# Longer rows for the streamed operands of a two-layer decoder trunk: 640 words in place of 528

## The chip, the cores and the metric

The kernel runs on one core of a Trainium2 chip. The metric is the device time of one execution in microseconds (us), measured over several executions and given as their median. Beside it stands one profiled execution, whose trace lists every instruction of the five engines: TensorE (PE, with its weight loads as PEld), VectorE (DVE), ScalarE (ACT), GpSimd (POOL) and SyncE (SP, which here only issues DMAs).

## The reference

A trunk of two layers works on 528 tokens (16 learned ones and 512 of the input) of width 1024. Everything is in float32.

```python
h = concat([meta, x])                                   # 528 x 1024
# layer 0
proj = h @ w_in_ab                                      # 1024 -> 512 + 3 * 512
a_out = s5_mixer(u, ...); b_out = stick_breaking_attention(q, k, v)
h = layer_norm(ALPHA * h + concat([a_out, b_out]) @ w_out_ab, ...)
h = layer_norm(ALPHA * h + square(relu(h @ w_up + b_up)) @ w_down + b_down, ...)   # 1024 -> 4096 -> 1024
# layer 1
q, f_pre, i_in, g = split(h @ w_in_c, 4)                # 1024 -> 4 * 1024
h = layer_norm(ALPHA * h + hgrn2_mixer(q, f_pre, i_in, g, ...) @ w_out_c, ...)
h = layer_norm(ALPHA * h + square(relu(h @ w_up + b_up)) @ w_down + b_down, ...)
return h[16:]
```

## The kernel before

**Layout.** Activations lie transposed: channels on the 128 partitions, in `KC` = 8 rows of 128 channels, and the 528 tokens (`L`) along each row. So `h` is `[128, 8, 528]`. A float32 product is made of three products of a shorter format (`fp32r`): an activation is kept as a high part and a low part (`hh` and `hl`, for the hidden layer of the MLP `hidh` and `hidl`, for the outputs of the HGRN heads `mh` and `ml`), a weight as `wh` and `wl`.

**The stages.** `STAGES` lists them in the order in which they run: `uqk`, `v` (projections of layer 0), then the state-space and attention part, `glu`, `out_ab`, `up00`, `down00`, `up01`, `down01` (the MLP in two halves), four times `f`, `q`, `i` (projections of layer 1, with the HGRN heads between their products), `g`, `out_c`, and `up10` to `down11`. Each engine has its own list of instructions, written out by hand; semaphores order them against each other, and no scheduler stands between.

**The products.** Weights come in slots of 2048 words per partition, three of them in a ring: a DMA brings `raw`, ACT makes `wh` (line 1056), POOL subtracts for `wl` (line 491). The inner loop is `products` (line 637 is its matmul). For one output tile of 128 channels it walks the rows `kc` of the activations, 8 of them (16 for the hidden layer). For every row it loads a block of 128 weights and streams the row's tokens, three times:

```python
lh, ll = wh[:, c % RING, w0:w0 + P], wl[:, c % RING, w0:w0 + P]
todo = [(lh, rh), (lh, rl), (ll, rh)]
for k, (lhs, rhs) in enumerate(todo):
    for b, a, z_ in spans(name):
        mm = pe.matmul(pb[:, bank + b, 0:z_ - a], lhs, rhs[:, a:z_], ...)
```

`spans` is one piece of the tokens 16 to 527 (512 columns) in the stages named in `TOK` (`q0` to `q3`, `g`, `out_c`, and the MLP of layer 1), and two halves of 264 columns in all others. The text below calls the products of one row a **row group**: six matmuls of 264 columns, or three of 512. In the stages `v` and `i` (lines 695 to 697) the two operands change places: the tokens are the block that is loaded, and the weights are streamed.

**Places in SBUF.** Buffers are laid down one after the other per partition, in the order of the source; a buffer that is closed gives its place to the next. The first tensor, `h`, begins at byte 16512, which is 128 past a multiple of 512. A row of 528 words is 2112 bytes, 64 more than a multiple of 512, so in `hh`, `hl`, `hidh`, `hidl`, `mh` and `ml` each row begins 64 bytes further than the one before, counted from a multiple of 256 or of 512. The text calls the start byte of a streamed piece, modulo 256, its **remainder**. The weights' slots and the blocks in them are multiples of 512 bytes, so every block has the remainder of the slots' base.

**Other buffers that the change touches.** `sqs` holds sums of squares: in the layer norms (ACT line 1263, POOL line 507) and in the HGRN heads (ACT line 1314). `kd` holds the keys of the eight heads (DVE line 1837, read on PE by `keys`, lines 927 to 932), `qd` the queries. `on` holds the output of each head: DVE's `finish` uses it as scratch and writes it (line 1880), `gate` reads it (line 1896).

Of the kernel before, what the change touches and what calls it, by code (L numbers as in the profile page):

```python
# [7 lines left out]
F32 = mybir.dt.float32  # L8
F32R = mybir.dt.float32r
I32 = mybir.dt.int32  # L10

P = 128
D = 1024
KC = D // P
SEQ, NMETA = 512, 16
L = SEQ + NMETA
LH = L // 2
LPAD = 640
ALPHA = 4.0 ** 0.25
LN_EPS = 1e-5  # L20
RMS_EPS = 1e-6
# [76 lines left out]
def trunk(nc, x, meta, w_in_ab, s5_lam_re, s5_lam_im, s5_log_dt, s5_b_re, s5_b_im, s5_c_re, s5_c_im,  # L98
          s5_d, s5_w_glu, s5_b_glu, w_out_ab, w_in_c, hgrn_gamma, hgrn_norm_g, w_out_c,
          ln_mix_g, ln_mix_b, mlp_w_up, mlp_b_up, mlp_w_down, mlp_b_down, ln_mlp_g, ln_mlp_b, out):  # L100
    with ExitStack() as ctx:
        def sb(name, shape, dt=F32, where=ctx):
            return where.enter_context(nc.sbuf_tensor(name, shape, dt))
# [12 lines left out]
        cm = sb("cm", [P, 2, 2, 4, 5, 32], F32, mi)  # L116
        ss = sb("ss", [P, 2, 2, 4, NCH + 1], F32, mi)
        mi.close()
        hh = sb("hh", [P, KC, L], F32R)
        hl = sb("hl", [P, KC, L], F32R)  # L120
        sqs = sb("sqs", [P, L])
        wh = sb("wh", [P, RING, SLOT], F32R)
        raw_home = ExitStack()
        raw = sb("raw", [P, RING, SLOT], F32, raw_home)
# [41 lines left out]
        qs = sb("qs", [P, L], F32, m0b)  # L166
        ks = sb("ks", [P, LPAD], F32, m0b)
        vs = sb("vs", [P, NBLK, P], F32, m0b)
# [3 lines left out]
        w_att = sb("w_att", [P, 2, 512], F32, m0b)  # L172
        m0b.close()
        m0.close()

        def carve(src, at, shape):
            n = 1
            for k in shape:
                n *= k
            names = [f"a{k}" for k in range(len(shape))]  # L180
            return src[:, at:at + n].rearrange(f"p ({' '.join(names)}) -> p {' '.join(names)}", **dict(zip(names, shape)))
# [6 lines left out]
        m1 = ExitStack()  # L188
        v1 = sb("v1", [P, NBLK, D], F32, m1)
        m1k = ExitStack()  # L190
        kd = sb("kd", [P, 8, L], F32, m1k)
        qd = sb("qd", [P, 8, L], F32, m1k)
        m1k.close()
        mh = sb("mh", [P, 8, L], F32R, m1)
        ml = sb("ml", [P, 8, L], F32R, m1)
        on = sb("on", [P, 8, L], F32, m1)
        elast = sb("elast", [P, 8, HGC], F32, m1)
        sg = sb("sg", [P, L], F32, m1)
        bc = sb("bc", [P, L], F32, m1)
# [11 lines left out]

        m2 = ExitStack()
        hidh = sb("hidh", [P, 16, L], F32R, m2)
        hidl = sb("hidl", [P, 16, L], F32R, m2)
        m2.close()
        m3 = ExitStack()
        o_tok = sb("o_tok", [P, 4, D], F32, m3)
# [33 lines left out]
        def flat(name, ap):  # L252

            return ap[:, NMETA:L] if name in TOK else ap
# [231 lines left out]
        def _(pool):  # L486
# [75 lines left out]
            pool.memset(vis[:, :], 1.0).then_inc(att_consts, 1)  # L562
            pool.memset(ks[:, L:LPAD], 0.0).then_inc(att_consts, 1)
            pool.wait_ge(att_consts, 4)
# [838 lines left out]
        def _(dve):  # L1403
            me = Chain(dve, dve_self)
            TT, TS, STT = dve.tensor_tensor, dve.tensor_scalar, dve.scalar_tensor_tensor
            def wait_tile(name, t):

                dve.wait_ge(*emptied(name, t))
# [297 lines left out]
            def residual(name):  # L1706

                _, _, t0, tiles = STAGES[name]
                for t in range(tiles):
                    hm = flat(name, h[:, t, :])  # L1710
                    wait_tile(name, t)
                    STT(hm, hm, ALPHA, flat(name, tmp[:, (t0 + t) % 2, :]), ALU.mult, ALU.add).then_inc(tmp_free, 1)  # L1712

# [87 lines left out]
            def mlp(layer):  # L1801
                hidden(f"up{layer}0")
                residual(f"down{layer}0")
                hidden(f"up{layer}1")
                layer_norm(2 * layer + 1, 1.0, cols_b[:, 39 + 8 * layer:40 + 8 * layer])

            layer_norm(0, ALPHA)
            mlp(0)
# [66 lines left out]
            def finish(i):  # L1875

                dve.wait_ge(ms_out, i + 1)
                inv_sqrt(rg[:, 16:L], sg[:, 16:L], on[:, i, 16:L], sg[:, 16:L], i + 3)
                dve.wait_ge(o_out, 2 * i + 2)
                TT(on[:, i, 16:L], sg[:, 16:L], total[:, 16:L], ALU.mult).then_inc(normed, 1)  # L1880
# [44 lines left out]
            for n in range(8):  # L1925
# [11 lines left out]
                if n == 4:  # L1937
                    take_ms(7)
                    finish(7)
            layer_norm(2, ALPHA)  # L1940
            mlp(1)
# [28 lines left out]
```

## Time and profile before

| | |
|---|---|
| median of 3 runs (lowest, highest) | 1576.85 us (1576.85, 1576.99) |
| the profiled execution | 1577.32 us |
| its span, first to last instruction | 1575.6 us |
| PE busy | 1424.1 us (90%) |
| DVE, ACT, POOL busy | 754.2, 542.6, 605.7 us |
| matmuls of line 637 | 6624 |

The span is what the trace covers; the profiled execution is 1.7 us longer than it, and 0.5 us above the median.
### The profile page before, as it was taken

The page shows a single profiled execution, that of the slowest core. Times are in us where ns is not written, and L with a number is a line of the kernel's source. Part 1 is how long each engine was busy: PE and PEld are TensorE (multiplying, and loading weights), DVE is VectorE, ACT ScalarE, POOL GpSimd, SP SyncE. Part 2 cuts the span into 40 slices and gives each one's busy share as a digit, 9 for nine tenths or more (in the row PEclk, how much of TensorE's full clock was granted, in tenths as well). Part 3 has the DMA queues.
Part 4 walks back from the last instruction along what each step waited for, and adds up shares of the span by engine and source line. Part 5 has one row for each costly group of instructions (what it writes and reads, how often), then busy time and mean ns, then how long its engine had stood idle before and what let it go on. Part 6 is the DMA issues. An engine that isn't in the chain of part 4 may idle for free.

```text
span 1575.6 us, 20067 instructions
## 1 busy us (share of the span) xinstructions
PE 1424.1 (90%) x8518; PEld 1233.2 (78%) x8518; DVE 754.2 (48%) x1123; ACT 542.6 (34%) x794; POOL 605.7 (38%) x233
## 2 busy tenths in 40 slices
PE   6977539997979999999997999999888999999996
PEld 5977524446969999999996888988766888888874
DVE  6994995444574400243135358566457420144134
ACT  3253415554352212222135334325434322232222
POOL 2424513321553443443454323223465344444450
PEclk9988867779989999999998999999999999999997
DMA  5311000000212332323321212111221333232321
GB/s 159 107 54 54 1 1 0 1 1 27 81 54 81 106 83 81 107 81 87 102 81 54 69 39 81 54 54 54 80 81 54 100 88 106 82 108 80 107 54 53
DMA packets 142041, 108.15 MB, mean 69 GB/s; under 512 B 8096, under 2 KB 139376, under 8 KB 141952
## 3 DMA queue, kind: packets, MB, share of 16 engines
q1 hardware_dynamic: 141552, 106.77, 22.9%
q8 instruction: 67, 1.10, 0.3%
q14 instruction: 22, 0.18, 0.0%
q10 hardware_dynamic: 400, 0.11, 0.0%
HBM read 104.77 MB, written 2.10 MB: 68 GB/s over the span
## 4 chain that ended last, share of the span: by engine, by line
PE 77%; DVE 13%; ACT 5%; issue 2%; POOL 2%; DMA 1%; SPq 0%; DVEq 0%; POOLq 0%; ACTq 0%
PE pb L637 59%; PE pb L862 2%; PE pb L695 2%; DVE uqk L1596 2%; PE pb L696 2%; PE pb L697 2%; PE pb L960 2%; DVE h L1784 2%; PE pb L881 2%; PE pb L851 1%; PE pb L705 1%; DVE h L1770 1%; PE pb L866 1%; POOL sqs L507 1%; DVE h L1755 1%
## 5 line engine op out<-in xcount | busy, mean ns | idle before, releaser
L491 POOL TENSOR_TENSOR wl<-raw,wh 128x2048 fp32r<-128x2048 f32 x97 | 455.4, 4696 | 700.0 <-ACT wh L1056 700.0
L637 PE MATMUL pb<-hh,wh 128*128 128x264 f32 (+1 forms) x1376 | 364.9, 324 | 29.8 <-ACT hh L1270 19.5
L637 PE MATMUL pb<-hh,wl 128*128 128x264 f32 (+1 forms) x1376 | 358.9, 320 | 0.0
L637 PE MATMUL pb<-hl,wh 128*128 128x264 f32 (+1 forms) x1376 | 353.7, 319 | 0.6 <-POOL hl L523 0.6
L637 PEld LDWEIGHTS pb<-hh,wh 128*128 128x128 f32 x1376 | 232.3, 193 | 54.3 <-issue 25.9
L637 PEld LDWEIGHTS pb<-hh,wl 128*128 128x128 f32 x1376 | 231.3, 193 | 16.9
L637 PEld LDWEIGHTS pb<-hl,wh 128*128 128x128 f32 x1376 | 227.9, 191 | 18.6 <-POOL hl L523 1.2
L637 PE MATMUL pb<-hidh,wh 128*128 128x264 f32 (+1 forms) x768 | 206.0, 322 | 3.1 <-POOL wl L491 3.1
L637 PE MATMUL pb<-hidl,wh 128*128 128x264 f32 (+1 forms) x768 | 205.7, 322 | 0.0
L637 PE MATMUL pb<-hidh,wl 128*128 128x264 f32 (+1 forms) x768 | 205.1, 321 | 0.0
L1056 ACT ACTIVATE wh<-raw 128x2048 fp32r<-128x2048 f32 x97 | 184.9, 1906 | 1.5 <-DMA raw<-in_w_in_c 1.4
L1795 DVE TENSOR_TENSOR tmq<-tmp 128x528 f32<-128x528 f32 (+1 forms) x64 | 65.0, 1016 | 196.1 <-ACT tmp L1211 196.1
L637 PEld LDWEIGHTS pb<-hidh,wh 128*128 128x128 f32 x768 | 127.9, 188 | 15.8 <-POOL wl L491 3.7
L637 PEld LDWEIGHTS pb<-hidl,wh 128*128 128x128 f32 x768 | 127.4, 188 | 11.7 <-issue 0.5
L637 PEld LDWEIGHTS pb<-hidh,wl 128*128 128x128 f32 x768 | 127.5, 188 | 10.9
L1211 ACT ACTIVATE tmp<-pb,cols_a 128x528 f32<-128x528 f32 (+1 forms) x64 | 44.3, 695 | 251.8 <-PE pb L637 251.8
L1712 DVE SCALAR_TENSOR_TENSOR h<-h,tmp 128x528 f32<-128x528 f32 (+1 forms) x16 | 11.2, 700 | 168.7 <-ACT tmp L1210 168.7
L1210 ACT ACTIVATE tmp<-pb 128x528 f32<-128x528 f32 (+1 forms) x30 | 18.1, 602 | 189.7 <-PE pb L637 189.6
L695 PE MATMUL pb<-wh,hh 128*128 128x256 f32 (+1 forms) x240 | 71.0, 296 | 13.6 <-ACT v L1113 10.6
L696 PE MATMUL pb<-wl,hh 128*128 128x256 f32 (+1 forms) x240 | 69.3, 289 | 0.0
L697 PE MATMUL pb<-wh,hl 128*128 128x256 f32 (+1 forms) x240 | 69.3, 289 | 0.0
L1733 DVE SCALAR_TENSOR_TENSOR h<-h,tmp 128x528 f32<-128x528 f32 (+1 forms) x16 | 11.9, 745 | 114.1 <-ACT tmp L1211 80.2
(344 smaller groups left out, 1908.1 us busy)
## 6 DMA issues: line engine op xcount, KB each, us to landing
raw<-in_mlp_w_up SPq DMA_DIRECT2D x32, 1024.0 KB, 5.4
raw<-in_mlp_w_down SPq DMA_DIRECT2D x32, 1024.0 KB, 5.6
raw<-in_w_in_c SPq DMA_DIRECT2D x16, 1024.0 KB, 5.4
raw<-in_w_in_ab SPq DMA_DIRECT2D x8, 1024.0 KB, 5.9
raw<-in_w_out_ab SPq DMA_DIRECT2D x4, 1024.0 KB, 4.8
raw<-in_w_out_c SPq DMA_DIRECT2D x4, 1024.0 KB, 4.9
x_tok<-in_x SPq DMA_DIRECT2D x2, 1024.0 KB, 8.7
out_h<-o_tok SPq DMA_DIRECT2D x4, 512.0 KB, 3.1
```

The source lines that it names most:

```text
L491: pool.tensor_tensor(wl[:, c % RING, :], raw[:, c % RING, :], wh[:, c % RING, :].bitcast(F32), ALU.subtract).then_inc(w_lo, 1)
L637: mm = pe.matmul(pb[:, bank + b, 0:z_ - a], lhs, rhs[:, a:z_], start=first and hi and k == 0, stop=last and k == len(todo) - 1)
L695: pe.matmul(o, hh[:, kc, a:a + rows], wh[:, c % RING, w], start=kc == 0, stop=False)
L696: pe.matmul(o, hh[:, kc, a:a + rows], wl[:, c % RING, w], start=False, stop=False)
L697: mm = pe.matmul(o, hl[:, kc, a:a + rows], wh[:, c % RING, w], start=False, stop=kc == KC - 1)
L862: mm = pe.matmul(pb[:, u, 0:UW[u]], ntri[:, :], sp[:, n % 2, 0:UW[u]], start=False, stop=u == 0, skip_group_check=True)
L881: mm = pe.matmul(pb[64 * hd:64 * hd + 64, 5 + hd, UQ[u] - 16:512], vs[:, b, 64 * hd:64 * hd + 64], w_att[:, n % 2, 0:c], start=u == 0, sto ...
L960: mm = pe.matmul(pb[:, 5, a:a + 64], d1[:, :, c - 1], qd[:, i, NMETA + a:NMETA + a + 64], start=False, stop=c == HGC - 1, skip_group_check ...
L1056: act.activation(wh[:, c % RING, :], raw[:, c % RING, :], ACT.Copy).then_inc(w_hi, 1)
L1211: return act.activation(cols(name, tmp[:, par, :]), o, func, bias=bias(t))
L1596: ins = STT(ut[:, :, t], ut[:, :, t], cols_b[ps, 52 + q:53 + q], pb[32 * t:32 * t + 32, y_bank(q) + p // 2, (p % 2) * NCH:(p % 2 + 1) * NC ...
L1795: me.step(TT(a, r, r, ALU.mult))
```

## The change

Rows of `hh`, `hl`, `kd`, `qd`, `mh`, `ml`, `hidh` and `hidl` become 640 words long: 112 unused words (`LEAD`), then the 528 tokens. All rows of a buffer then have the same remainder. `on` is no longer a buffer: the name stands for `kd`. `sqs` moves to behind the buffers of layer 0. All indices in the rest of the program stay as they were.

```diff
 LPAD = 640
+LEAD = 112
@@
-        hh = sb("hh", [P, KC, L], F32R)
-        hl = sb("hl", [P, KC, L], F32R)
-        sqs = sb("sqs", [P, L])
+        hh = sb("hh", [P, KC, LEAD + L], F32R)[:, :, LEAD:]
+        hl = sb("hl", [P, KC, LEAD + L], F32R)[:, :, LEAD:]
         wh = sb("wh", [P, RING, SLOT], F32R)
@@
         m0b.close()
         m0.close()
+        sqs = sb("sqs", [P, L])
@@
         m1k = ExitStack()
-        kd = sb("kd", [P, 8, L], F32, m1k)
-        qd = sb("qd", [P, 8, L], F32, m1k)
+        kd = sb("kd", [P, 8, LEAD + L], F32, m1k)[:, :, LEAD:]
+        qd = sb("qd", [P, 8, LEAD + L], F32, m1k)[:, :, LEAD:]
         m1k.close()
-        mh = sb("mh", [P, 8, L], F32R, m1)
-        ml = sb("ml", [P, 8, L], F32R, m1)
-        on = sb("on", [P, 8, L], F32, m1)
+        mh = sb("mh", [P, 8, LEAD + L], F32R, m1)[:, :, LEAD:]
+        ml = sb("ml", [P, 8, LEAD + L], F32R, m1)[:, :, LEAD:]
+        on = kd
@@
         m2 = ExitStack()
-        hidh = sb("hidh", [P, 16, L], F32R, m2)
-        hidl = sb("hidl", [P, 16, L], F32R, m2)
+        hidh = sb("hidh", [P, 16, LEAD + L], F32R, m2)[:, :, LEAD:]
+        hidl = sb("hidl", [P, 16, LEAD + L], F32R, m2)[:, :, LEAD:]
```

On all five engines the built program has the same instructions in the same order, with the same shapes and waits; apart from line numbers only start bytes and row steps of operands differ. The start bytes, from the built programs, with the remainder modulo 512 in brackets:

| operand | before | after |
|---|---|---|
| base of `hh`, `hl` | 33408 (128), 50304 (128) | 33408 (128), 53888 (128) |
| their first token, of row `kc` | (128 + 64 kc) | (64) |
| their token 16 | (192 + 64 kc) | (128) |
| base of `wh`, `wl`, of every block | 69312 (192), 93888 (192) | 74368 (128), 98944 (128) |
| base of `hidh`, `hidl` | 131776 (192), 165568 (192) | 138944 (192), 179904 (192) |
| their first token, of row `kc` | (192 + 64 kc) | (128) |
| their token 16 | (256 + 64 kc) | (192) |
| token 16 of `mh`, `ml` | (256 + 64 kc) | (192) |
| `sqs` | 67200 | 136832 |
| end of the last buffer | 228384 | 225824 |

So after the change the tokens 16 and on begin at a multiple of 512 bytes counted from the buffer's own base, and 128 or 192 bytes past one in SBUF itself.

## Rows read from the trace of the kernel before

**Rows 1.** The page: span, busy times, and the granted clock by slice.

```profile
span 1575.6 us, 20067 instructions
PE 1424.1 (90%) x8518; PEld 1233.2 (78%) x8518; DVE 754.2 (48%) x1123; ACT 542.6 (34%) x794; POOL 605.7 (38%) x233
PEclk9988867779989999999998999999999999999997
```

**Rows 2.** The chain that ended last, its two longest pieces: start, length, what, count.

```profile
464.43 323.44 PE pb L637 x2646
...
1200.92 306.74 PE pb L637 x1323
```

**Rows 3.** Stretches of 100 us inside these pieces: busy us (instructions), clock, DMA share.

```profile
500.00:600.00 100.00, 100.00 (x820) 100.00 (x819) 23.52 (x31) 24.94 (x22) 41.23 (x9) 1.00 0.34 95
1300.00:1400.00 100.00, 100.00 (x433) 81.07 (x432) 17.15 (x22) 23.87 (x21) 41.80 (x9) 1.00 0.33 95
```

**Rows 4.** Groups by shape, line 637: busy us, mean ns, idle before.

```profile
L637 PE MATMUL pb<-hh,wh 128*128 128x264 f32 x992 | 207.4, 291 | 20.8 <-ACT hh L1270 13.1 <-DVE hl L1704 6.9 <-ACT tmp L1211 0.6
L637 PE MATMUL pb<-hh,wh 128*128 128x512 f32 x384 | 157.5, 410 | 9.0 <-ACT hh L1270 6.4 <-DVE tmp L1824 1.9 <-ACT tmp L1211 0.6
L637 PE MATMUL pb<-hidh,wh 128*128 128x264 f32 x512 | 104.6, 285 | 1.4 <-POOL wl L491 1.4
L637 PE MATMUL pb<-hidh,wh 128*128 128x512 f32 x256 | 101.4, 396 | 1.7 <-POOL wl L491 1.7
L637 PE MATMUL pb<-mh,wh 128*128 128x512 f32 x64 | 26.7, 418 | 4.0 <-ACT tmp L1361 3.9
```

**Rows 5.** PE's timeline in `up00`, one tile: first lines of its eight row groups.

```profile
470.38 0.41 PE L637 MATMUL pb<-hh,wh 128*128 128x264 f32 x2
...
471.11 0.41 PE L637 MATMUL pb<-hh,wh 128*128 128x264 f32 x2
...
471.84 0.41 PE L637 MATMUL pb<-hh,wh 128*128 128x264 f32 x2
...
472.58 0.41 PE L637 MATMUL pb<-hh,wh 128*128 128x264 f32 x2
...
473.32 0.40 PE L637 MATMUL pb<-hh,wh 128*128 128x264 f32 x2
...
474.05 0.41 PE L637 MATMUL pb<-hh,wh 128*128 128x264 f32 x2
...
474.77 0.41 PE L637 MATMUL pb<-hh,wh 128*128 128x264 f32 x2
...
475.51 0.41 PE L637 MATMUL pb<-hh,wh 128*128 128x264 f32 x2
...
476.25 0.41 PE L637 MATMUL pb<-hh,wh 128*128 128x264 f32 x2
```

**Rows 6.** PE's timeline in `down10`, rows 0 to 3 of a tile.

```profile
1345.55 0.40 PE L637 MATMUL pb<-hidh,wh 128*128 128x512 f32 x1
...
1346.25 0.40 PE L637 MATMUL pb<-hidh,wh 128*128 128x512 f32 x1
...
1346.95 0.39 PE L637 MATMUL pb<-hidh,wh 128*128 128x512 f32 x1
...
1347.64 0.39 PE L637 MATMUL pb<-hidh,wh 128*128 128x512 f32 x1
...
1348.33 0.40 PE L637 MATMUL pb<-hidh,wh 128*128 128x512 f32 x1
```

**Rows 7.** DVE by line: ns min/median/max, first and last start, forms.

```profile
L1799 DVE TENSOR_TENSOR hidl<-tmq,hidh x64: 691/700/709, 465.7 to 1459.1; 128x528 fp32r<-128x528 f32 x32, 128x512 fp32r<-128x512 f32 x32
L1837 DVE TENSOR_TENSOR kd<-tmp,tmq x8: 707/708/709, 862.7 to 1026.4; 128x528 f32<-128x528 f32 x8
```

**Rows 8.** Timelines of POOL and DVE in the layer norm of `out_ab`.

```profile
429.22 4.58 POOL L491 TENSOR_TENSOR wl<-raw,wh 128x2048 fp32r<-128x2048 f32 x1 [0.48 <-ACT wh L1056]
...
429.73 4.63 DVE L1755 TENSOR_TENSOR h<-h,tmp 128x528 f32<-128x528 f32 x1 [2.23 <-ACT tmp L1210]
```

## The prediction

> **What bounds the kernel now.** I read the page first. PE is busy for 1424.1 of 1575.6 us; the other engines for half of the span or less [rows 1]. A busy PE need not be the bound, so next the chain that ended last: 323.44 us of it from 464.43 on are 2646 matmuls of line 637 without a break, and 306.74 us from 1200.92 on another 1323 [rows 2]. Inside these pieces the clock is granted at 1.00, which is 2.4 GHz, and POOL and DMA are busy for 0.41 and 0.34 of the time or less [rows 3]: nothing is late for PE there. The time is that of a stream of matmuls, and a change of layout can act on it by the cost of one matmul, or on the rest by the waits between engines.
>
> What a matmul costs in the stream: 323.44 / 2646 = 122.2 ns for 264 columns, 306.74 / 1323 = 231.9 ns for 512 [rows 2]. At 2.4 columns per ns the columns alone would be 110.0 and 213.3 ns, so there are 12 and 18 ns on top. A row group is then 733 ns on average (six of 264), or 696 ns (three of 512).
>
> Does the place of a row matter now? The eight row groups of one tile of `up00` start at 470.38, 471.11 and so on to 476.25: they last 0.73, 0.73, 0.74, 0.74, 0.73, 0.72, 0.74, 0.74 us [rows 5]. The tile begins with row 0, whose remainder (start modulo 256) is 128, and each row adds 64. So remainders 0 and 64 go with 0.74, remainder 128 with 0.73, 192 with 0.73 and 0.72. In `down10`, rows 0 to 3 with remainders 0, 64, 128, 192 last 0.70, 0.70, 0.69, 0.69 us [rows 6]. The view resolves 10 ns, so each is good to some 5 ns. There is a swing of about 1%, and its period is four rows, that is 256 bytes. Nothing sets the start on a multiple of 512 apart: in the tile of `up00`, row 6 starts on one, and its 0.74 is also what row 2, on an odd multiple of 256, takes.
>
> **The change, part by part.**
>
> *Instructions.* None is added, removed or moved; only start bytes differ. So there are no new waits and no queue is passed. Sharing `kd` with `on` is the one edit that could need order: DVE's `finish` writes a head's row after `head_output` and `mean_squares`, which follow by data from the products that read the row's keys, and `mh`, which is written still later, lay over `kd` before too. `sqs` has the same readers and writers at another place. Both cost nothing, with no work needed to cover them.
>
> *DVE, ACT, POOL.* Line 1799 writes `hidl` rows at four remainders and takes between 691 and 709 ns in all 64 cases, line 1837 writes the eight rows of `kd` in 707 to 709 ns [rows 7]. Those engines don't feel the place of a row. Cost 0, bounded by the spread of line 1837 at 2 ns for each of some hundreds of instructions, of which few are on the path: under 0.5 us.
>
> *PE.* Now all rows of a buffer have one remainder, and it isn't 0: in the stages of 264 columns 64 for `hh` and `hl` (their second half 96) and 128 for the hidden rows; in those of 512 columns 128 for `hh` and `hl`, 192 for the hidden rows and for `mh` and `ml`. The weight blocks go from 192 to 128. The row groups [rows 4]: with 264 columns 992 / 2 = 496 on `hh` and 512 / 2 = 256 on the hidden rows; with 512 columns 384 on `hh`, 256 on the hidden rows, 64 on `mh`. The trace has no stream in which the remainder stays the same, so what the swing becomes has to be bounded, by three readings of the same rows.
>
> Reading A, the start shifts. A group's length here is from its first start to the next group's, and the next group always lies 64 bytes further. If a place makes a row's first columns come earlier or later, and the rate of the stream is the same, then the groups are long and short by turns and the mean is untouched. With one remainder for all, each group takes the mean. The sum is 0.
>
> Reading B, the streamed row's own place sets the group's length. Against means of 734 and 695.6 ns: `hh` at 64 takes 0.74, +6 ns x 496 = +3.0 us; hidden rows at 128, 0.73, -4 ns x 256 = -1.0; `hh` of 512 columns at 128, 0.69, -5.6 ns x 384 = -2.2; the 320 others at 192, 0.69, -1.8. Sum -2.0 us; with half a step of the view on the groups, from about -5 to +3.
>
> Reading C, the distance between streamed row and weight block counts, because both are read at once. Before, the blocks stood at 192 for every row, so remainder 192 was distance 0. After: `hh` of 264 columns at distance 192, as remainder 128 before, 0.73, -4 ns x 496 = -2.0 us; hidden rows at distance 0, as 192 before, 0.725, -9 ns x 256 = -2.3; `hh` of 512 columns at distance 0, 0.69, -2.2; the 320 others at distance 64, as 0 before, 0.70, +4.4 ns x 320 = +1.4. Sum -5.1 us.
>
> The outer bounds: all groups at the dearest length seen, +6 ns x 752 + 4.4 ns x 704 = +7.6 us; all at the cheapest, -9 ns x 752 - 5.6 ns x 704 = -10.7 us. The stages `v` and `i`, with 720 matmuls against 6624, have the same question and are inside these bounds.
>
> On this the Trainium skill says that nothing should depend on place at all: its page "SBUF — State Buffer", section "Who interferes with whom", gives PE two independent read ports, one for the streamed operand and one for the weight load, and holds that PE waits on nobody. "TensorE: Matmul & The Clock Gate", in the part on 56 ns, has a warm matmul at its columns by 2.4 GHz plus about 2.5 ns, 215.8 ns for 512. By these pages the sum would be 0, for another reason than reading A. The trace doesn't agree: it has 231.9 ns, and groups that differ by 10 ns with the place of the row.
>
> *The sum.* I take reading A, 0 us. For it speaks that short follows long at a regular beat. Against B and C: each fits the rows as well, but they pull in different directions for the same stages, and none has a row of its own. The profiled time stays 1577.3 us (1575.6 and the 1.7 around it), which is 0.5 above the median; the sum is 0, so the median stays 1576.8 us.
>
> **The rivals.**
>
> *Faster, by the distance to the weights (reading C).* About -5 us, 1571.8 us, somewhat less if the rounded 0.725 and 0.69 flatter it. For it: both operands come out of the same memory while the stream runs, and before no row had a constant distance. Against it: the best remainder, 192, may as well be a property of the row alone. Chance 0.24.
>
> *Slower, by a lock between POOL and DVE.* In the layer norm of `out_ab`, POOL starts a 4.58 us `wl` at 429.22, and DVE's addition at 429.73 takes 4.63 us until it is over; free, such an addition takes some 0.7 us [rows 7, 8]. This is on the path, since PE waits for the norm. If PE's pace shifts so that one more DVE instruction of a norm comes behind such a `wl`, it costs 4.63 - 0.70 = +3.9 us, 1580.7 us. It decides where DVE comes less than 0.51 us (429.73 - 429.22) on the other side of POOL's start. Against it: both are released by the same tile of PE, and a norm's last tile shifts by ten ns a group, well under that margin. Chance 0.10. The opposite, a lock that goes away, is as large: 0.04.
>
> *Place alone (reading B).* -2 us, 1574.8 us, with ends on both sides. Chance 0.12.
>
> *The change doesn't do what it says.* This is certain in one respect: no token begins at a multiple of 512 in SBUF. If a multiple of 512 had been worth something, nothing of it would come; the rows show no such worth, so this gives 0 us and joins reading A.
>
> *One remainder fixes a bad beat.* If the short groups are paid for by what went before them, a constant place might hold every group at the dearest length: up to +7.6 us, 1584.4 us. Chance 0.06; its mirror image is in the bound of -10.7 us.
>
> **How the numbers follow.** A change of this kernel can be told from none at about 0.2%, 3.2 us. Reading A holds 0.44: the likeliest, 1576.8 us, its own range 1575 to 1578.5 us. Faster by over 0.2%, under 1573.7 us: nearly all of C, the low end of B and the lost lock, 0.22 + 0.03 + 0.04 = 0.29. Slower, over 1580.0 us: the lock, the bad beat and the top end of B, 0.10 + 0.06 + 0.02 = 0.18. The same: 0.53. The range reaches down past C to 1571 us and up past the lock to 1581.5 us; outside are the ends of the outer bounds.
>
> **What the profile after would show.** The two long pieces of the chain should again hold 2646 and 1323 matmuls of line 637. Under A they last 323 and 307 us, and each row group 0.73 and 0.70 us, now without the swing. Under B the stages on `hh` with 264 columns show 0.74 throughout and those on hidden rows 0.73; under C 0.73 and 0.72 or 0.73, and with 512 columns 0.69 on `hh` but 0.70 on hidden rows. DVE's lines 1799 and 1837 should keep their 700 and 708 ns, and the 4.6 us additions in the norms their number. What would make the prediction wrong is a rate of the stream, not a shift of its starts, that depends on where a row lies.

## The result and the profile after

The changed kernel takes 1564.73 us (median of 11 runs, 1559.08 to 1575.08), the kernel before beside it 1577.08 us (11 runs, 1575.62 to 1591.1). The ratio is 0.9915, 95% interval [0.9887, 0.9943]: 0.85% faster, below the range that was given.

The page of the changed kernel, line for line with [rows 1]; its own execution took 1574.94 us, one of the longest of the eleven.

```profile
span 1573.2 us, 20067 instructions
PE 1419.7 (90%) x8518; PEld 1227.9 (78%) x8518; DVE 756.5 (48%) x1123; ACT 543.0 (35%) x794; POOL 604.2 (38%) x233
PEclk9988857777989999999999999999999999999997
```

The span is only 2.4 us shorter. But the two long pieces of the chain (start, length, what, count), which answer to [rows 2], are another matter. Line numbers are one higher than before.

```profile
469.28 317.81 PE pb L638 x2646
...
1203.94 301.60 PE pb L638 x1323
```

The same matmuls now take 5.6 and 5.1 us less, 120.1 and 228.0 ns each against 122.2 and 231.9. The timeline of PE shows how: three first lines of row groups in `up00` (264 columns, from 480.89 on), three in `up10` on `hh` (512 columns, from 1216.30 on), three in `down10` on the hidden rows.

```profile
480.89 0.40 PE L638 MATMUL pb<-hh,wh 128*128 128x264 f32 x2
...
481.61 0.40 PE L638 MATMUL pb<-hh,wh 128*128 128x264 f32 x2
...
482.33 0.40 PE L638 MATMUL pb<-hh,wh 128*128 128x264 f32 x2
...
1216.30 0.39 PE L638 MATMUL pb<-hh,wh 128*128 128x512 f32 x1
...
1216.98 0.39 PE L638 MATMUL pb<-hh,wh 128*128 128x512 f32 x1
...
1217.66 0.39 PE L638 MATMUL pb<-hh,wh 128*128 128x512 f32 x1
...
1346.16 0.39 PE L638 MATMUL pb<-hidh,wh 128*128 128x512 f32 x1
...
1346.85 0.39 PE L638 MATMUL pb<-hidh,wh 128*128 128x512 f32 x1
...
1347.53 0.39 PE L638 MATMUL pb<-hidh,wh 128*128 128x512 f32 x1
```

Every group of 264 columns lasts 0.72 us, where [rows 5] had 0.72 to 0.74; with 512 columns it is 0.68 on `hh` and 0.69 or 0.68 on the hidden rows, where [rows 6] had 0.69 and 0.70. The swing of before is gone, and no constant remainder took the mean: all lie at or under the shortest group of before. (Below what this view resolves a small beat is left: in `up00` and `up01` the groups last 718 and 722 ns by turns.) Taken over all row groups that no wait interrupts, from first start to next first start (250 to 435 groups of each kind), the lengths are 720.1 ns on `hh` and 720.2 on the hidden rows with 264 columns, 681.2 and 686.8 ns with 512. In the kernel before the means were 732.8 ns on `hh` and 733.7 on the hidden rows with 264 columns, 695.6 and 695.1 with 512. DVE's lines 1800 and 1838 (1799 and 1837 before) have 700 and 709 ns as medians, as [rows 7] had 700 and 708.

What the streams gain doesn't show in this one span because another part took longer: the attention part, from the last product of `v` to the first of `glu`, 232.9 us against 226.9. Why, is in the granted clock. In the stretch from 332 to 366 us of the attention (busy us of each engine, then clock) the profile of before has

```profile
332.00:366.00 34.00, 29.91 (x88) 14.47 (x86) 15.53 (x49) 19.21 (x49) 8.45 (x8) 0.80 0.00 1
```

In the changed kernel the same stretch, with two stretches of the streams under it that answer to [rows 3]:

```profile
332.00:366.00 34.00, 33.60 (x68) 15.38 (x66) 13.04 (x42) 15.70 (x37) 5.96 (x5) 0.50 0.00 0
...
500.00:600.00 100.00, 100.00 (x836) 100.00 (x835) 25.72 (x34) 25.02 (x22) 38.59 (x9) 1.00 0.33 93
1300.00:1400.00 100.00, 100.00 (x440) 82.25 (x439) 17.46 (x22) 23.88 (x21) 41.79 (x9) 1.00 0.33 95
```

The attention ran there at the lower level, 0.50 or 1.2 GHz, PE was busy for nearly all of it, and 20 matmuls fewer fell into the stretch. In the streams the clock is at 1.00 as before, and 836 and 440 matmuls stand for 820 and 433.

The runs of both kernels order themselves by this clock. The changed kernel takes 1559.08 and 1563.61 us at a mean clock of 0.938 and 1574.94 at 0.928; the kernel before, in the 26 runs beside the first four experiments, 1575.04 and 1576.94 us at 0.938 and 1590.88 to 1591.64 at 0.928. At equal clock the change is worth some 15 us at 0.938 (means of the two runs each, 1576.0 - 1561.3) and 16 at 0.928, where the changed kernel has one run.

### The profile page after: what moved, and what is told of

Read it like the earlier page. It is cut to its first block, busy times and chain, and to the rows that moved or that the text cites. A ratio compares the mean times of both kernels' runs of the same rounds, so it can differ in the third digit from the quotient of the medians.

```text
span 1573.2 us, 20067 instructions
## 1 busy us (share of the span) xinstructions
PE 1419.7 (90%) x8518; PEld 1227.9 (78%) x8518; DVE 756.5 (48%) x1123; ACT 543.0 (35%) x794; POOL 604.2 (38%) x233
## 4 chain that ended last, share of the span: by engine, by line
PE 75%; DVE 15%; ACT 5%; issue 2%; POOL 2%; DMA 0%; DVEq 0%; SPq 0%; POOLq 0%; ACTq 0%
PE pb L638 56%; PE pb L863 2%; DVE h L1785 2%; PE pb L696 2%; PE pb L697 2%; PE pb L698 2%; DVE uqk L1597 2%; PE pb L882 2%; PE pb L852 2%; PE pb L706 1%; DVE h L1771 1%; PE pb L961 1%; PE pb L867 1%; POOL sqs L508 1%; DVE h L1756 1%
## 5 line engine op out<-in xcount | busy, mean ns | idle before, releaser
L638 PE MATMUL pb<-hh,wh 128*128 128x264 f32 (+1 forms) x1376 | 361.7, 322 | 30.0 <-ACT hh L1271 19.5
L638 PE MATMUL pb<-hh,wl 128*128 128x264 f32 (+1 forms) x1376 | 354.9, 317 | 0.0
L638 PE MATMUL pb<-hl,wh 128*128 128x264 f32 (+1 forms) x1376 | 349.0, 315 | 0.9 <-POOL hl L524 0.9
```

## The experiments

The question was what a constant remainder changes: the step from row to row (the remainder differs from that of the group before; the step theory), the place of the streamed row, the place of the weight block, or the distance between the two. Lengths of row groups are means as above; "distance" is row minus weight block, modulo 256, and with 264 columns that of the first half, since the second begins 32 bytes further.

**Weights alone.** `e1_old_rows_w128`, on the kernel before:

```diff
+        pad = sb("pad", [P, 112])
         wh = sb("wh", [P, RING, SLOT], F32R)
```

> The kernel before with one thing of the change: 112 unused words ahead of the weight buffers, so that every weight block lies at remainder 128 as after the change, while the rows keep their 528 words and go on by 64 bytes each. Step theory (a row group costs more when its remainder differs from that of the group before): nothing is gained, row groups of 733 and 695 ns on average as before, the two long streams 323 and 307 us, time within 0.2% of the kernel before. Weight-place theory (the move of the weight blocks from 192 to 128 did it): groups of 720 and 681 to 687 ns, streams 318 and 302 us, about 0.8% faster.

1583.08 us, ratio 1.0002 [0.9974, 1.003]. The two long pieces:

```profile
464.24 323.98 PE pb L638 x2646
...
1207.38 306.75 PE pb L638 x1323
```

Nothing is gained, so the move of the weights alone is not the cause. But the swing moved with them on `hh`, whose rows stayed where they were: the longest groups of 264 columns, some 739 ns on average, are now on rows at remainder 0 in place of 64, the shortest of 512, 690 ns, at 128 in place of 192. The row's own place doesn't decide; the distance does, since both moves keep it.

**Long rows, old place of the weights.** `e2_long_rows_w192`, on the changed kernel (the second pad holds what follows at its remainder):

```diff
+        pad = sb("pad", [P, 16])
         wh = sb("wh", [P, RING, SLOT], F32R)
@@
         sqs = sb("sqs", [P, L])
+        pad2 = sb("pad2", [P, 112])
```

> The changed kernel with 16 unused words ahead of the weight buffers and 112 behind the sums of squares: weight blocks at 192 as before the change, all streamed rows where the change put them. Step theory: streams of 318 and 302 us stay. Distance theory (row minus weight block sets the group): the hidden rows of 512 columns come to distance 0 and take the 681 ns that the rows of hh have at that distance after the change; the rows of hh come to distance 192 and take another length. Place theory (the row's own remainder): 681 ns on hh and 687 on the hidden rows stay. Time within 0.3% of the changed kernel by all three but distance, which may cost up to 0.5%.

1575.17 us, ratio 0.9969 [0.9945, 0.9993].

```profile
472.30 321.73 PE pb L640 x2646
...
1209.45 304.97 PE pb L640 x1323
```

PE's timeline has the first lines of three row groups in `down10`, 0.68 us apart, and of three in `up11` on `hh`, 0.70 us apart:

```profile
1345.76 0.39 PE L640 MATMUL pb<-hidh,wh 128*128 128x512 f32 x1
...
1346.44 0.39 PE L640 MATMUL pb<-hidh,wh 128*128 128x512 f32 x1
...
1347.12 0.39 PE L640 MATMUL pb<-hidh,wh 128*128 128x512 f32 x1
...
1400.20 0.39 PE L640 MATMUL pb<-hh,wh 128*128 128x512 f32 x1
...
1400.90 0.39 PE L640 MATMUL pb<-hh,wh 128*128 128x512 f32 x1
...
1401.60 0.39 PE L640 MATMUL pb<-hh,wh 128*128 128x512 f32 x1
```

The hidden rows of 512 columns, now at distance 0, take 680.4 ns, as distance theory said; `hh`, at distance 192, goes to 700.0, and with 264 columns, at distance 128, to 737.7 ns, more than the mean of before. Constant remainders alone are not worth much: the pieces are 1.7 and 1.8 us under [rows 2], where the change was 5.6 and 5.1 under. Two thirds of the gain in the streams hang on 64 bytes between rows and weights. That is the step theory's end as the sole cause. (The buffers behind the weights, which the other engines use, moved with them; but those engines are busy for well under half of a stretch of the streams, and 239 of the 249 groups on these hidden rows last 680 ns, so the distance that counts is not to them.)

**Everything 384 bytes on.** `e3_all_384_on`, on the changed kernel:

```diff
+        pad = sb("pad", [P, 96])
         h = sb("h", [P, KC, L])
```

> The changed kernel with 96 unused words ahead of everything, so that every buffer lies 384 bytes further: tokens 16 and on of hh begin at a true multiple of 512, weight blocks too, all distances between rows and weights as after the change. Distance theory: group lengths unchanged, 720, 720, 681 and 687 ns. Place theory: the lengths on hh (now at 0, before at 128) and on the hidden rows (now at 64, before at 192) change. A theory that a true multiple of 512 is worth something: the 512-column groups on hh fall below 681 ns. Step theory says nothing of the lengths but that no swing comes back. Time within 0.3% of the changed kernel.

1568.76 us, ratio 0.9913 [0.9871, 0.9955].

```profile
468.74 317.85 PE pb L639 x2646
...
1200.97 301.57 PE pb L639 x1323
```

The groups have 720.2, 720.3, 681.1 and 686.9 ns, each within 0.2 of the changed kernel. The place alone is worth nothing, and neither is a true multiple of 512.

**Rows of 576 words.** `e4_rows_576`:

```diff
-LEAD = 112
+LEAD = 48
```

> The changed kernel with rows of 576 words in place of 640: remainders modulo 256 stay the same for every row and equal to those of the change, while modulo 512 they alternate between two values 256 apart. If the period is 256 bytes: streams of 318 and 302 us and all group lengths as after the change. If it is 512: every group differs from the one before, and by the step theory the lengths go back to 733 and 695 ns, streams of 323 and 307 us, about 0.8% slower than the changed kernel.

1565.96 us, ratio 0.9922 [0.9898, 0.9947], pieces of 317.86 and 301.59 us, the four lengths within 0.2 ns of the change. At a constant distance modulo 256 it makes no difference that the starts alternate modulo 512.

**Other distances.** `e5_weights_at_0` has 32 unused words ahead of `wh` and 96 behind `sqs`, `e6_weights_at_160` 8 and 120, `e7_weights_at_96` 120 and 8, with the diff of `e2_long_rows_w192` otherwise.

> The changed kernel with the weight blocks at remainder 0 (32 unused words ahead of them, 96 behind the sums of squares), all rows where the change put them. Distances, row minus weight block: hh of 264 columns 64, hidden rows of 264 columns 128, hh of 512 columns 128, hidden rows of 512 columns 192. Two of these are not measured yet. Pure distance theory (a group has a length by its distance, and before, where the distance took four values in turn, the groups were the mean of the four): the missing lengths are 4 x 733.7 - 720 - 720 - 738 = 757 ns for 264 columns at 64, and 4 x 695.5 - 681 - 687 - 700 = 714 ns for 512 columns at 128; some 20 us slower than the kernel before, 1.3%. Step theory (in the kernel before, the change of the distance from group to group costs by itself): the missing lengths are no longer than the longest known, 738 and 700 ns, and the time is at most 6 us above the kernel before.

> The changed kernel with the weight blocks at remainder 160 (8 unused words ahead, 120 behind the sums of squares). Distances: hh of 264 columns 160, hidden rows of 264 columns 224, hh of 512 columns 224, hidden rows of 512 columns 32. If the length goes smoothly with the distance: 264 columns at 160 between 720 and 738 ns, at 224 some 720; 512 columns at 224 between 681 and 700, at 32 between 681 and 687. If 64 bytes is the grain of the memory and a row that starts inside one costs more, all of these are longer than their neighbours at multiples of 64.

> The changed kernel with the weight blocks at remainder 96 (120 unused words ahead, 8 behind the sums of squares). Distances: hh of 264 columns 224, hidden rows of 264 columns 32, hh of 512 columns 32, hidden rows of 512 columns 96. By distance alone, hh of 512 columns takes here what the hidden rows take with the weights at 160, and hh of 264 columns what the hidden rows take there; any difference between the two would be the row's own place.

`e5_weights_at_0` took 1581.41 us, ratio 1.001 [0.9972, 1.0047]: constant rows and aligned weights, and no faster than before. The other two were run once, 1581.05 and 1572.68 us, for the lengths alone:

| distance | 0 | 32 | 64 | 96 | 128 | 160 | 192 | 224 |
|---|---|---|---|---|---|---|---|---|
| 264 columns, ns | 720 | 725 | 732 | | 738, 739 | 720 | 720 | 720 |
| 512 columns, ns | 681, 680 | 700, 700 | 687 | 700 | 697 | | 700 | 700 |

Where two stand, they are from `hh` and the hidden rows in different kernels: by distance they agree within 2 ns. An empty cell was not measured. It doesn't go smoothly: 32 bytes from the best distance of 512 columns lies 700. Nor do all rows off a multiple of 64 cost more: 264 columns take 720 at 160 and 224. The means hide a rest: in `e2_long_rows_w192`, with the same distance of 128, the groups on `hh` take 740 ns in `up00` (737 and 743 by turns) and 733 in `up01`. The missing two of the pure distance theory, 757 and 714 ns, came out as 732 and 697; the means of the four constant lengths at 0, 64, 128 and 192 are 728 and 691 ns, and the kernel before had 734 and 695.5. So a part of its time, 4 to 6 ns a group, came on top of the distances.

**A distance that goes back and forth.** `e10_rows_608`, with `LEAD = 80`:

> The changed kernel with rows of 608 words, 2432 bytes, so that the distance to the weight block goes back and forth between two values from row to row: hh of 264 columns 64 and 192, hidden rows of 264 columns 128 and 0, hh of 512 columns 128 and 0, hidden rows of 512 columns 192 and 64. The lengths at a constant distance are known: 732 and 720, 738 and 720, 697 and 681, 700 and 687 ns. If a group's length comes from its distance alone, the means are 726, 729, 689 and 693 ns. If the change of distance from group to group costs by itself, as the means of the kernel before (734 and 695.5 ns against 728 and 691 from the four constant lengths) suggest, they are some 4 to 6 ns longer.

1585.95 us once; pieces of 322.81 and 306.14 us, nearly those of [rows 2].

```profile
468.14 322.81 PE pb L638 x2646
...
1208.70 306.14 PE pb L638 x1323
```

The means are 730.0, 734.6, 696.4 and 690.1 ns: 4, 5 and 7 ns above the constant lengths for three kinds of groups, and 3 below for the fourth. Changing distances mostly cost, but it isn't a fixed price per step. The kernel before shows the same in its own trace: `up00` and `up01` stream the same rows past weights at the same remainder, and yet the eight row groups of a tile last on average

| row | 0 | 1 | 2 | 3 | 4 | 5 | 6 | 7 |
|---|---|---|---|---|---|---|---|---|
| `up00`, ns | 733 | 733 | 737 | 738 | 734 | 723 | 733 | 743 |
| `up01`, ns | 726 | 733 | 724 | 737 | 726 | 733 | 724 | 737 |

The profile of `e12_before_again` has the same within 2 ns. So where the distance changes with every row, a group's length is not a function of its distance.

**The second half.** `e11_second_at_256`:

```diff
-            return [(0, NMETA, L)] if name in TOK else [(0, 0, LH), (1, LH, L)]
+            return [(0, NMETA, L)] if name in TOK else [(0, 0, LH), (1, 256, L)]
```

> The changed kernel with the second half of every 264-column product taken from token 256 to the end, 272 columns, in place of 264 to the end: its remainder is then that of the first half, where now it lies 32 further. The results of the second half are thereby shifted by 8 tokens, which leaves out the last 8. If a half that starts 32 bytes off costs something, the group grows by less than the 10 ns (3 matmuls of 8 more columns at 2.4 per ns) that the added columns take, from 720 to under 730 ns; if it costs nothing, the group takes 730 ns. Stages of 512 columns as in the changed kernel.

1598.87 us once, and the first piece grew to 335.35 us:

```profile
472.97 335.35 PE pb L638 x2646
```

The groups take 760 and 758 ns, some 30 and 28 more than the 720 ns of the change and the 10 ns for the added columns. Neither outcome that was expected came: the version is much dearer. Whether that lies in the place of the second half or in its 272 columns, this run doesn't separate.

**The hidden rows at 128.** `e9_hidden_at_128`, the version to which the table points:

```diff
         sqs = sb("sqs", [P, L])
+        pad = sb("pad", [P, 112])
```

> The changed kernel with 112 unused words behind the sums of squares, so that the hidden rows, mh and ml begin at remainder 128 in the stages of 512 columns, as hh does, and at 64 in those of 264. Distance theory: the 320 groups of 512 columns on hidden rows and on mh come from distance 64 to 0 and from 687 to 681 ns, the 256 of 264 columns from distance 0 to 192, 720 ns at both; 1.9 us less than the changed kernel. Place theory is out by now; a theory in which hh and the hidden rows differ by something else leaves 687 ns.

1565.17 us, ratio 0.9916 [0.9883, 0.9949].

```profile
456.08 317.78 PE pb L639 x2646
...
1190.11 300.17 PE pb L639 x1323
```

The 512-column groups on hidden rows and `mh` go to 680.1 and 680.8 ns, and the second piece loses another 1.4 us. In the whole time this is inside the spread that the clock makes; the two versions can't be told apart by it.

**The attention part.** `e8_change_again` is the changed kernel, `e12_before_again` the kernel before.

> The changed kernel itself once more, for the part between the stages v and glu, which took 6 us more in its first profile than before. If that is a lower granted clock that depends on the execution, another execution has another clock there and another length, with group lengths of 720, 681 and 687 ns as before; if it is a wait that the new layout brings, the 6 us are there again at the same clock.

> The kernel before once more, with a profile. Its first profile had 227.0 us between the last product of the stage v and the first of glu, and the profiles of the changed kernel 232.9 and 229.3. If the granted clock of that part differs from execution to execution whatever the layout, this execution may have another length there, up to some 14 us more (the spread of its times, 1575 to 1591 us, over the lowest), at a lower clock, with row groups of 734 and 695.5 ns as in the first profile. If the long rows cost time there, it stays at 227 us.

`e8_change_again` took 1572.6 us, with 229.3 us from `v` to `glu` in place of 232.9, and in the stretch from 332 to 366 us the clock at 0.75:

```profile
332.00:366.00 34.00, 31.11 (x90) 15.41 (x91) 15.92 (x50) 18.42 (x47) 7.59 (x7) 0.75 0.00 1
```

The same holds for the whole part. From the last product of `v` to the first of `glu`, the profiles of the kernel before, the change, `e8_change_again`, `e9_hidden_at_128` and `e6_weights_at_160`, the last four with long rows, have (length, busy us of each engine, clock):

```profile
138.01:364.95 226.94, 162.68 (x595) 98.50 (x592) 151.53 (x319) 100.99 (x244) 75.18 (x71) 0.74 0.02 5
...
136.26:369.17 232.91, 169.50 (x595) 99.53 (x592) 150.92 (x319) 101.15 (x244) 75.20 (x71) 0.72 0.02 5
...
135.04:364.30 229.26, 165.79 (x595) 100.67 (x592) 151.92 (x319) 101.22 (x244) 75.22 (x71) 0.73 0.02 5
...
136.67:356.38 219.71, 157.39 (x596) 96.69 (x593) 150.22 (x319) 100.94 (x244) 75.38 (x71) 0.77 0.02 5
...
135.89:370.91 235.02, 171.99 (x596) 101.72 (x593) 151.48 (x319) 101.54 (x244) 75.21 (x71) 0.71 0.02 5
```

So the 6 us are no wait of the new layout; the length goes with the granted clock, which differs between executions. `e12_before_again`, at 1575.85 us, had 226.8 us again, and `e1_old_rows_w128`, with old rows too, 226.9, all at 0.74. How the kernel before varies there is thus not seen in these profiles, only in its times.

## Why the prediction was wrong

**The bound and the covers** were right. The chain is still PE's stream, and DVE's lines kept their durations. The lock between POOL and DVE neither came nor went: 22 DVE instructions take over 4 us in both profiles, together 105.7 us before and 105.4 after. The norms have two such additions before, that of [rows 8] and the first line here, and two after, the other lines:

```profile
1168.16 4.64 DVE L1755 TENSOR_TENSOR h<-h,tmp 128x512 f32<-128x512 f32 x1 [2.21 <-ACT tmp L1210]
...
434.35 4.62 DVE L1756 TENSOR_TENSOR h<-h,tmp 128x528 f32<-128x528 f32 x1 [2.23 <-ACT tmp L1211]
...
1170.02 4.62 DVE L1756 TENSOR_TENSOR h<-h,tmp 128x512 f32<-128x512 f32 x1 [2.22 <-ACT tmp L1211]
```

That sharing `kd` and moving `sqs` cost nothing was not tested by itself.

**The step that failed is the sum: "I take reading A, 0 us."** It took the swing between groups for a shift of starts with a constant rate behind it. Most lengths at a constant remainder are far from the mean of before: 720, 681 and 687 ns, and in `e2_long_rows_w192` and `e5_weights_at_0` 738 and 700. It is the rate that depends on the layout, which the last sentence of the prediction had named as what would make it wrong. That short follows long at a regular beat spoke for nothing, since a rate that depends on the place beats in the same way, and since there is a beat even where no place changes (737 and 743 ns in `up00` of `e2_long_rows_w192`). The beat was misread besides: in `up00` it is one of eight rows, as 733 and 723 ns for rows 1 and 5 show (the view's 0.73 and 0.72), and not of four.

**Reading C had the cause, with too small a size.** The distance between streamed row and weight block is what `e1_old_rows_w128`, `e2_long_rows_w192` and `e3_all_384_on` single out, and reading B, the place alone, falls with `e3_all_384_on`. Its prices were mis-sized: it took the group length at a distance from a stream in which the distance moves on with every row. That gave 0.73, 0.725, 0.69 and 0.70 us where constant distances measure 720, 720, 681 and 687 ns. Term by term, against the means of before: `hh` of 264 columns -12.7 ns x 496 = -6.3 us, for -2.0; hidden rows -13.5 x 256 = -3.5, for -2.3; `hh` of 512 columns -14.4 x 384 = -5.5, for -2.2; the 320 others -8.4 x 320 = -2.7, for +1.4. Together -18.0 us, for -5.1.

**The outer bounds** were drawn from the lengths in view, cheapest 0.725 and 0.69. The measured lengths lie below both, so the "bound" of -10.7 us was none. Too narrow as well was what the prediction took for distinguishable, 0.2% or 3.2 us, from three runs within 0.14 us: eleven runs of the same kernel lie between 1575.62 and 1591.1 us.

**What of the 18.0 us is missing in the times**, 12.35 us of difference between the medians, is about half the clock: at equal clock the difference is 15 to 16 us. The other half can be placed, but its cause stays open. From the first product of `f0` to the first of `up10`, a part where engines wait for each other often, the profile of the change takes 348.2 us where before it took 344.0. In order, the kernel before, the change, `e1_old_rows_w128` (old rows) and `e8_change_again` (the change):

```profile
841.84:1185.87 344.03, 324.56 (x1890) 282.17 (x1891) 202.58 (x230) 143.23 (x211) 125.07 (x43) 0.96 0.20 62
...
840.65:1188.88 348.23, 326.28 (x1891) 283.25 (x1891) 202.52 (x230) 143.32 (x211) 124.52 (x43) 0.95 0.20 61
...
842.22:1192.35 350.13, 330.49 (x1891) 284.85 (x1891) 202.83 (x230) 143.24 (x211) 124.64 (x43) 0.94 0.20 61
...
835.73:1186.48 350.75, 329.30 (x1890) 283.44 (x1891) 202.61 (x230) 143.56 (x211) 124.33 (x43) 0.94 0.20 61
```

Here too the length goes with the clock in both layouts, and at 0.94 the change is no faster than the old rows, though by the terms above the 256 row groups of this part should save some 3 us. PE is idle there for 19.5 us in the profile before and 22.0 in that of the change, but for 19.7 in `e3_all_384_on`, the same layout moved as a whole; the long rows don't force these waits, and no experiment separated them.

**What stays open** is the rule behind the table of distances. The measured lengths show that the distance modulo 256 bytes decides at a constant layout, up to some 7 ns, and `e10_rows_608` and the two stages of the kernel before that the neighbours' distances or the history of the stream count too, with either sign.

## What to carry to other kernels

When one engine's stream is the whole time, look for a swing with a period in its instructions, and treat it as a rate until something shows that it is only a shift; a layout that holds the good case for every row is cheap to try. Measure the candidates at a constant layout, not out of the mixture: the best constant cases lay below everything that the mixture showed. What counts here is where the two operands lie to each other, so a pad of 64 bytes elsewhere can take back most of what longer rows gave.

## What the runs showed of the hardware

In these streams, where every float32r matmul has a weight load of its own, a matmul's time at a constant layout depends on the distance between its moving rows and the block of weights, modulo 256 bytes: 227 to 233 ns for 512 columns (680 to 700 for three), 120 to 123 for 264 (720 to 739 for six), at the same granted clock of 1.00. The Trainium skill's page "SBUF — State Buffer", section "Who interferes with whom", has PE's two read ports, one for the moving rows and one for the weight load, independent; the runs here don't agree with that, since the same rows and weights cost 2.8% more at another distance (`hh` of 512 columns, 681.2 ns for a group after the change and 700.0 in `e2_long_rows_w192`). That section speaks of engines that hold each other up and names no operand's place: that nothing should depend on place was the prediction's own conclusion from it. That PE waits for no other engine, which it says too, is not what these runs test.

A true multiple of 512 bytes made no difference of more than 0.2 ns in 680 (`e3_all_384_on`), and neither did rows whose starts lie on one and the other side of 256 by turns, modulo 512 (`e4_rows_576`).

The same program had mean granted clocks from 0.928 to 0.938 in eleven executions, with 16 us between them. In a profile of one of them the engine had 0.50 for 34 us of attention while it was busy for 33.60.
